# Sine layers of the Hyena filter as two interleaved chains, rope cosine product on VectorE

### What is the reference?

```python
def rope_1d(x, pos):            # on the queries and keys of both attention groups
    half = x.shape[-1] // 2
    inv = ROPE_BASE ** (-jnp.arange(half, dtype=F32) / half)
    ang = pos[:, None] * inv[None, :]
    cos, sin = jnp.cos(ang)[None, :, None, :], jnp.sin(ang)[None, :, None, :]
    x1, x2 = x[..., :half], x[..., half:]
    return jnp.concatenate([x1 * cos - x2 * sin, x2 * cos + x1 * sin], -1)

def hyena_filter(L, p):         # feats (L, 33), filt_w1 (33, 64), filt_w2 (64, 64)
    ...
    z = jnp.sin(fr * (feats @ p['filt_w1'] + p['filt_b1']))
    z = jnp.sin(fr * (z @ p['filt_w2'] + p['filt_b2']))
    filt = z @ p['filt_w3'] + p['filt_b3']
    return filt * jnp.exp(-dist[:, None] * deltas[None, :])
```

### Which lines change?

In `prelude` the product of the raw tile with the cosine table, 128x512 f32, goes from POOL to DVE. It is placed in the queue where it was, ahead of the sine product. In `mix_hyena` each sine layer is two chains, one for each half of 512 tokens, and each chain does two pieces of 256 tokens one after the other; the chains alternate step by step. `rr`, `ii` and `kf` are split between the chains, which have dependency markers of their own (`r_fc`), and four one-column memsets on DVE tie these to the old marker `r_X`.

```diff
@@ prelude
-            tt(S, "pool", ta, rw, cs[:, 0, CH(c)], ALU.mult, [r_raw[b_], r_cs], [r_raw[b_]])
+            tt(S, "dve", ta, rw, cs[:, 0, CH(c)], ALU.mult, [r_raw[b_], r_cs], [r_raw[b_]])
@@ mix_hyena
+        r_fc = [[R("fc%d%d" % (a_, c_)) for c_ in range(2)] for a_ in range(2)]
+
+        def sin_chain(layer, c):
+            cs_ = slice(c * 256, (c + 1) * 256)
+            for hh in range(2):
+                q_ = slice(c * 512 + hh * 256, c * 512 + (hh + 1) * 256)
+                pb, pr = self.pbank()
+                if layer == 0:
+                    mm(S, [(pb[0:64, 0:256], k_["fw1"][0:33, l, :], feats[0:33, q_], True, True)], [r_X, r_k], [pr])
+                else:
+                    mm(S, [(pb[0:64, 0:256], k_["fw2"][0:64, l, :], z1[0:64, q_], True, True)], [r_fc[0][c], r_k], [pr])
+                yield
+                bcol = 1 + layer
+                rg = R("tmp")
+                ts(S, "dve", rr[0:64, cs_], pb[0:64, 0:256], fs[:, l, 0:1], ALU.mult, [pr, r_k], [r_fc[1][c]],
+                   s2=fs[:, l, bcol:bcol + 1], op1=ALU.add)
+                yield
+                cp(S, "dve", ii[0:64, cs_], rr[0:64, cs_], [r_fc[1][c]], [r_fc[1][c]])
+                yield
+                cp(S, "dve", kf[0:64, cs_], ii[0:64, cs_], [r_fc[1][c]], [r_fc[1][c]])
+                yield
+                tt(S, "dve", rr[0:64, cs_], rr[0:64, cs_], kf[0:64, cs_], ALU.subtract, [r_fc[1][c]], [r_fc[1][c]])
+                yield
+                dst = (z1 if layer == 0 else z2)[0:64, q_]
+                act(S, dst, rr[0:64, cs_], AF.Sin, [r_fc[1][c]], [r_fc[0][c] if layer == 0 else r_X], scale=TWO_PI)
+                yield
+
         for c in range(2):
-            pb, pr = self.pbank()
-            mm(S, [(pb[0:64, :], k_["fw1"][0:33, l, :], feats[0:33, CH(c)], True, True)], [r_X, r_k], [pr])
-            sin_layer(pb, pr, z1[0:64, CH(c)], 1)
+            S.op("dve", lambda e, c=c: e.memset(rr[0:64, c * 256:c * 256 + 1], 0.0), [r_X], [r_fc[1][c], r_fc[0][c]])
+        zip2([sin_chain(0, 0), sin_chain(0, 1)])
+        zip2([sin_chain(1, 0), sin_chain(1, 1)])
         for c in range(2):
-            pb, pr = self.pbank()
-            mm(S, [(pb[0:64, :], k_["fw2"][0:64, l, :], z1[0:64, CH(c)], True, True)], [r_X, r_k], [pr])
-            sin_layer(pb, pr, z2[0:64, CH(c)], 2)
+            S.op("dve", lambda e, c=c: e.memset(rr[0:64, c * 256:c * 256 + 1], 0.0), [r_fc[1][c], r_fc[0][c]], [r_X])
```

More of the change, by code:

```diff
@@ L1190, in sin_layer, with zip2 @@
             act(S, dst, rr[0:64, :], AF.Sin, [r_X], [r_X], scale=TWO_PI)
+        def zip2(gens):
+            gens = list(gens)
+            while gens:
+                for g__ in list(gens):
+                    try:
+                        next(g__)
+                    except StopIteration:
+                        gens.remove(g__)
+        r_fc = [[R("fc%d%d" % (a_, c_)) for c_ in range(2)] for a_ in range(2)]
[23 more added lines that the diff above has]
+                yield
```

### What does the profiler show before the change?

The page is one execution under the profiler, slowest core; times in us unless marked ns, Lnnn a source line. Parts: engine busy times, 40 slices in busy tenths (PEclk is TensorE's granted clock), DMA queues, the critical chain, the costliest instruction groups (busy, mean ns, idle before and its releaser), DMA issues.

```text
span 2618.3 us, 30304 instructions; the slowest of 8 cores (2592.7 to 2618.3 us)
## 1 busy us (share of the span) xinstructions
PE 1878.0 (72%) x10072; PEld 923.8 (35%) x10072; DVE 775.9 (30%) x1394; ACT 712.4 (27%) x1335; POOL 420.3 (16%) x463
## 2 busy tenths in 40 slices
PE   0299977553496574779997999655388757379994
PEld 0144435552222322434442444455132313224441
DVE  0121112353333634222112111236233734131112
ACT  0221132121252412141114111422254403051114
POOL 0121111232302003111110111111301102201110
PEclk9999988676698867889998999767689958789996
DMA  4989965499103203858774666200302122755561
GB/s 95 122 104 112 92 73 69 59 110 127 24 9 66 48 12 44 117 66 100 80 77 57 79 62 71 19 7 5 41 17 43 32 50 33 94 67 73 63 67 64
DMA packets 342558, 167.00 MB, mean 64 GB/s; under 512 B 115348, under 2 KB 337401, under 8 KB 341638
## 3 DMA queue, kind: packets, MB, share of 16 engines
q0 software_dynamic: 328608, 143.58, 46.5%
q1 hardware_dynamic: 13798, 21.48, 2.6%
HBM read 299.16 MB, written 9.45 MB: 118 GB/s over the span
## 4 chain that ended last, share of the span: by engine, by line
PE 62%; DMA 14%; issue 7%; ACT 7%; DVE 7%; POOL 2%; ACTq 0%; DVEq 0%; POOLq 0%; SPq 0%
PE ps L176 62%; DMA sb_mslot<-w_ada 5%; DMA sb_slot<-dftG 3%; ACT sb_arena L150 3%; DVE sb_arena L154 2%; DVE sb_arena L169 2%; DMA sb_slot<-w_in 1%; ACT sb_hT L150 1%; ACT sb_sqb L150 1%; ACT sb_rstd L150 1%; POOL sb_arena L154 1%; DMA sb_arena<-skT 1%; DMA sb_arena<-window 1%; DVE sb_arena L1256 1%; ACT L150 1%
## 5 line engine op out<-in xcount | busy, mean ns | idle before, releaser
L176 PE MATMUL ps<-sb_hT,sb_slot 128*128 128x512 bf16 x3392 | 769.6, 390 | 43.9 <-ACT sb_hT L150 30.0
L150 ACT ACTIVATE sb_arena<-ps 128x512 f32<-128x512 f32 (+5 forms) x600 | 310.6, 529 | 1042.6 <-PE ps L176 867.1
L176 PEld LDWEIGHTS ps<-sb_hT,sb_slot 128*128 128x128 bf16 x3392 | 337.3, 100 | 474.2 <-issue 101.6
L176 PE MATMUL ps<-sb_arena,sb_slot 128*128 128x512 bf16 x1920 | 418.8, 381 | 1.9 <-DVE sb_arena L165 1.1
L176 PE MATMUL ps<-sb_arena 128*128 128x512 bf16 (+5 forms) x1056 | 241.9, 306 | 63.8 <-DVE sb_arena L154 48.6
L176 PEld LDWEIGHTS ps<-sb_arena,sb_slot 128*128 128x128 bf16 x1920 | 188.2, 98 | 231.0 <-issue 7.2
L154 DVE TENSOR_TENSOR sb_arena<-sb_arena,ps 128x512 bf16<-128x512 f32 x176 | 121.0, 687 | 494.7 <-ACT sb_arena L150 494.7
L154 DVE TENSOR_TENSOR sb_arena<-sb_arena 128x256 f32<-128x256 f32 (+9 forms) x284 | 160.2, 588 | 154.2 <-ACT sb_arena L150 86.5
L176 PEld LDWEIGHTS ps<-sb_arena 128*128 128x128 bf16 (+1 forms) x1056 | 86.8, 99 | 200.3 <-issue 170.7
L154 DVE TENSOR_TENSOR sb_xT<-sb_xT,sb_f32s 128x512 f32<-128x512 f32 x96 | 66.5, 693 | 294.0 <-ACT sb_f32s L150 294.0
L176 PE MATMUL ps<-sb_sc_bf,sb_mslot 128*128 128x1 bf16 x1152 | 39.9, 164 | 158.0 <-DMA sb_mslot<-w_ada 152.0
(11 more groups left out here) (113 smaller groups left out, 1507.4 us busy)
## 6 DMA issues: line engine op xcount, KB each, us to landing
sb_mslot<-w_ada POOLq DMA_DIRECT2D x72, 512.0 KB, 7.0
sb_slot<-w_gate POOLq DMA_DIRECT2D x44, 512.0 KB, 7.8
sb_slot<-w_up POOLq DMA_DIRECT2D x44, 512.0 KB, 6.1
sb_slot<-w_down POOLq DMA_DIRECT2D x32, 704.0 KB, 8.3
sb_slot<-dftF POOLq DMA_DIRECT2D x16, 512.0 KB, 6.8
sb_slot<-dftG POOLq DMA_DIRECT2D x16, 512.0 KB, 8.0
sb_slot<-w_in POOLq DMA_DIRECT2D x6, 1024.0 KB, 9.4
sb_xT<-xT SPq DMA_DIRECT2D x8, 512.0 KB
```

What stands on the lines that cost most here:

```text
L150: S.op("act", lambda e: e.activation(out=out, in_=in_, func=func, bias=bias, scale=scale), reads, writes)
L176: inst = e.matmul(o, lhsT=l, rhs=r, start=st, stop=sp_)
```

### How fast was the old version?

| | before |
|---|---|
| time, median of 2 runs | 2612.93 us (2612.27 to 2613.58) |
| profiled execution: its time, its span | 2619.37 us, 2618.3 us (core 7, the slowest) |
| spans of the 8 cores | 2592.7 to 2618.3 us |
| busy PE, DVE, ACT, POOL | 72%, 30%, 27%, 16% of the span |
| chain that ended last | PE 62%, DMA 14%, issue 7%, ACT 7%, DVE 7%, POOL 2% |
| mean granted TensorE clock | 0.85 of full speed |

### Faster or slower?

The kernel now needs 2.0% less time.

| | before | after |
|---|---|---|
| median of all runs | 2614.78 us (10 runs) | 2565.63 us (11 runs) |
| ratio to before, 95% interval | | 0.9801 (0.9784 to 0.9818) |
| spans of the 8 cores, profiled execution | 2592.7 to 2618.3 us | 2543.3 to 2561.1 us |
| mean granted TensorE clock, by core | 0.848 to 0.853 | 0.855 to 0.860 |
| POOL busy, DVE busy, slowest core | 420.3, 775.9 us | 380.0, 784.6 us |

The ratio is 52 us off 2615 (48 to 56). Ratios in this text are of undisturbed runs: in some executions (4 of the 11 after the change) the cores of one die ran at a lower clock, and these are left out on both sides.

The account below looks back on a forecast made before the run. It took the kernel as PE-bound over most of its span, PE waiting on small operations in the touched stretches. 2 x (20 - 5 + 6) = 42 us, less 2 us, gave 2573 us, range 2557 to 2594.

Parts of the forecast that it names:

- Step 1: First pair of each attention part: rope adds end 9 us (global) and about 10.8 us (windowed) earlier, 20 us a layer.
- Step 2: Later attention pairs: the cosine product in DVE's queue delays each of 6 by 0.8 us net, 5 us a layer lost.
- Step 3: Sine layers: interleaved chains take 18 us instead of 24, about 12 at DVE's pace plus some 6, saving 6 a layer.
- The 2 us taken off for later waits: Whole kernel: 2 us subtracted from the 42 us sum for what later waits take back.
- within 2%: Whole kernel: the outcome that the time changes by no more than 2%, given chance 0.83.
- faster by over 2%: Whole kernel: the outcome that the time falls by more than 2%, given chance 0.15.
- The feared other side: Attention parts: first adds held by something else, such as a cache load, leaving only delays and overhead, about 2625 us.

### Why was the prediction right, and where its sizes were off?

The main cause of the gain: in the first pair of each attention part the cosine product of the rope stood in GpSimd's in-order queue behind memsets and the loads of the cached keys and values. The rope's adds waited for it, and behind them the copies out of PSUM for the next pair, and TensorE. In the windowed attention of layer 0 the product began 11.9 us after the matmul that released it, and 7.97 us of that were one load's issue waiting for an earlier load. With all cosine products left on GpSimd, and only the memset of `vpad` put behind the first pair and the loads behind the second, the kernel took 35 us less (ratio 0.9867, 0.9837 to 0.9898), against 39 us with the products moved to VectorE (0.985, 0.9825 to 0.9875). The whole change took 52 us less; the sine layers bring the rest.

The Trainium skill says in "PSUM — Partial Sum Buffer", section "Engine vs sequencer instructions", that the queues of ScalarE, VectorE and GpSimd are strict FIFO. The traces agree: the first windowed cosine product could have run at 816.4 us, when the same matmul released VectorE's sine product, and began at 828.23, right behind the last load's issue. With the queue reordered, the two products began together, at 808.50 and 808.52 us.

**Step 1, the first pairs come 9 us (global) and 10.8 us (windowed) earlier, 20 us a layer: right.** Measured from the start of the memset of `qpad`, the padded query buffer that the adds write, to the end of the first adds, as medians of the 8 cores: 9.3 and 11.4 us earlier in layer 0, 9.3 and 9.8 us in layer 1, together 39.8 us against 40.

**Step 2, the later pairs lose 0.8 us each, 5 us a layer: mis-sized.** From the end of the first adds to the first value projection, which is the time of the three later pairs, the windowed parts became 0.6 and 0.75 us shorter and the global parts 0.6 and 1.6 us longer (medians of the 8 cores): 0.8 us lost in all, against 10. With only the later pairs' products on VectorE the four attention stretches grew by 5.1 us for 12 pairs, 0.4 us each, and the time did not change (ratio 1.0005, 0.999 to 1.002). Three things were overlooked.

First, a delay costs only where the next operation waits for it. In the second global pair the adds ended 0.6 us later (8.26 us after the rope matmul started, 7.64 before), but the last copy out of PSUM had waited 0.61 us for TensorE anyway, and the distance to the next pair's rope matmul stayed at 13.5 us. In the third global pair there was no such slack: 13.6 us became 14.2.

Second, VectorE's adds were slower beside GpSimd than the sum allowed for. One 128x512 add took 1.18 to 1.56 us when a GpSimd product ran beside it and 0.69 us alone, four 64x512 adds 3.10 to 3.59 us against 2.60 us. That is given back with the product.

Third, TensorE's clock. Before, TensorE idled 12.73 us while the first windowed pair waited, and the rope matmuls of the second pair then took 3.75 us at 0.50 of full speed; after, it idled 1.42 us and they took 1.95 us at 1.00. So the distance from the second to the third windowed pair fell from 8.0 to 6.8 us, although the products had moved; with only the later pairs' products moved, where the idle time and the low clock stay, it rose to 8.6 us. That rise of 0.6 us is near the 0.8 of the prediction. The 1.8 us between 8.6 and 6.8 are the 1.8 us that the four rope matmuls became shorter: the faster clock, for which the prediction had no term, hid the loss.

The Trainium skill has a rule for this in "SBUF — State Buffer", section "Who interferes with whom": a VectorE instruction with two SBUF inputs contends with a GpSimd instruction that reads SBUF, and one with at most one SBUF input, outside the modes that use two ports, does not. The traces agree on both sides: the sine product, with one input in PSUM, took 0.69 us beside a GpSimd product, and an add of 64x512, with both in SBUF, up to 1.67 us against 0.69 alone. But ending this contention was not what paid: with the products left on GpSimd and its queue reordered, the adds still took up to 1.67 us and the gain was there.

The step also took the later pairs' move as independent of the first pairs'. With only the first pair's products on VectorE the kernel took 30 us less (0.9887, 0.9865 to 0.9909), since the second windowed pair now reached GpSimd before its second batch of loads was issued and waited there in turn (its sine product started at 812.94 us, its cosine products at 817.21), and the third pair's rope matmuls ran at 0.50 of full speed again. Moving the later pairs cost 0.8 to 1.6 us a stretch while the first pair was still late, and won 4.5 to 6.4 us a windowed stretch once it was early. The prediction added the pairs up as if each were alone.

**Step 3, the sine layers go from 24 to 18 us: right, with two terms off in opposite directions.** They took 17.5 and 16.9 us, and 17.1 and 16.9 us in the kernel with the chains alone (ratio 0.9937, 0.9913 to 0.996). The sum was 12 us of VectorE and 6 us of everything else. In layer 0, VectorE was busy 10.36 us and everything else took 7.1 us, so the total came closer than its parts. The records of VectorE's 36 operations add up to 12.24 us, which is the prediction's 12, but they overlap. A shorter piece costs more than half: a subtract of 64x256 took 0.42 us where 64x512 took 0.68 us. In "VectorE: DVE Perf Modes", section "The TRN2 errata", the Trainium skill gives an fp32 `tensor_tensor` add as (N+151)/0.96 ns, which is 691 ns for 512 elements and, as an estimate, 424 ns for 256. The traces agree for the subtract, within 3%. The prediction gave all of this to the overlap of the two chains. With the same pieces and markers but no alternation, the stretch still fell from 23.7 to 21.1 and 20.7 us. So well over a third of the gain comes from the shorter pieces and the split markers together, and the alternation gives the rest. The trace shows the markers at work (matmuls run ahead, and VectorE starts the next chain's piece while ScalarE does the Sin of this one), but the two were not tried apart.

**The 2 us taken off for later waits: not seen.** No stretch behind the changed ones grew by more than the cores differ. Together: 42 us forecast before that deduction, 53.2 us found in the stretches. Of the 11 us between, some 9 lie in step 2, 1 in the sine layers, and 1 behind the pairs. The time lies in the range because the range reached down to 56 us less. The gain of 52 us, 48 to 56, sits on the 2% line, so whether it was the forecast's "within 2%" (0.83) or its "faster by over 2%" (0.15) stays undecided. The feared other side, first adds held by something else such as a cache load, did not occur: the adds of the global part were released by the `qpad` memset, those of the windowed part by the products on VectorE.

### What carries over to other kernels?

When an operation is released late by a lightly loaded engine, look at what stands in front of it in that engine's queue before thinking of its speed: GpSimd was busy 16% of the span and cost 40 us. Reordering the queue (loads and memsets that are needed later, issued later) can be worth as much as moving the work, and the load issues that wait for earlier loads are the ones to keep out of the way. In this kernel the wait between the two `skT` loads comes from a dependency marker that they share, and as the queue's loads use three completion semaphores in turn, the load behind the second would wait for the first as well; loosening both was not tried. A wait that leaves TensorE idle can cost twice, here 12.73 us of idle time and then four matmuls in 3.75 instead of 1.95 us. And a chain that is made earlier may run into the next block of the same queue, so the moves of a first and a later stage cannot be priced one by one.

### What did the runs show of the hardware that was not expected?

VectorE operations that do not depend on each other overlap in the profile, and dependent ones stand apart. Four casts of 64x256 that came in pairs from independent chains took 0.88 us from the first start to the last end, starting 0.20 us apart; two that depended on each other took 0.67 us, starting 0.39 us apart. The casts themselves were recorded alike, 0.28 us in both kernels. Over one sine stretch the records of the 36 operations add up to 12.2 us alternating and 12.4 us in series, but as the first overlap, VectorE was busy 10.36 us against 12.15. So the alternation did not make an operation cheaper; it let the next one start before the record of the last had ended.
